# Holding uses back while two fills of "l" turns follow each other in TensorE's attention stream

### What is the reference?

```python
def block(i):
    ...
    rel = jax.nn.relu(jnp.einsum('bthd,bsd->bths', iq_b, ik_f) * (IDX_DIM ** -0.5))
    score = jnp.einsum('bths,bth->bts', rel, iw_b)
    score = jnp.where(admissible[None], score, -jnp.inf)
    _, idx = lax.top_k(score, top_k)
    ...
    logits = jnp.where(valid[:, :, None, :], logits, -jnp.inf)
    p = jax.nn.softmax(logits, axis=-1).astype(v.dtype)
    return jnp.einsum('bthk,btkhd->bthd', p, v_sel)
```

### What was edited?

TensorE's loop issues the fill of turn i+1 and then the use of turn i-1. Now it looks at the three turns after i: if the next is "l", one of the two behind it is "z", and none is "m", it issues no use as long as no more than two are outstanding before turn i. When the condition ends, all that are outstanding up to turn i-1 are issued behind the fill. In a stretch "z z l l z z" the fills of both "l" follow each other, and three uses follow the fill of the next "z".

```diff
         def att_pe():
             pe_fill(0)
+            used = 0
             for i in range(NTURN):
                 if i + 1 < NTURN - 1:
                     pe_fill(i + 1)
-                if i >= 1:
-                    pe_use(i - 1)
+                ahead = [t[0] for t in turns[i + 1:i + 4]]
+                hold = len(ahead) == 3 and ahead[0] == "l" and "z" in ahead[1:] and "m" not in ahead
+                while used < i and not (hold and i - used <= 2):
+                    pe_use(used)
+                    used += 1
             pe_fill(NTURN - 1)
```

### Where does the old version spend its time?

One profiled execution on the slowest core, in us unless ns is written; L12 is line 12 of the kernel. 1 busy time (PEld: TensorE's weight loads), 2 busy tenths in 40 slices (PEclk: granted clock), 3 DMA queues, 4 the chain that ended last, 5 costly groups with the idle time before them and its releaser, 6 DMA issues. The chain is left out here.

```text
span 2848.9 us, 66709 instructions; the slowest of 8 cores (2814.8 to 2848.9 us)
## 1 busy us (share of the span) xinstructions
PE 2370.5 (83%) x24731; PEld 1445.4 (51%) x25008; DVE 1601.8 (56%) x2467; ACT 1652.9 (58%) x2402; POOL 910.8 (32%) x1119
## 2 busy tenths in 40 slices
PE   3799995899945787877878888888865979999999
PEld 2455553788821333333334344444444956666666
DVE  0166884454428998897979887788872111111110
ACT  3344553455435788888888888888852233333332
POOL 0277895344552222032130303112201312222222
PEclk9788997999977999999999999999985589999999
DMA  6434443233210222222323334444446811111110
GB/s 210 166 127 145 168 171 118 77 87 83 52 72 22 71 91 96 105 96 97 120 97 134 126 140 137 140 152 154 160 141 213 304 71 39 38 38 38 38 38 23
DMA packets 95101, 313.10 MB, mean 110 GB/s; under 512 B 11456, under 2 KB 23872, under 8 KB 91584
## 3 DMA queue, kind: packets, MB, share of 16 engines
q1 hardware_dynamic: 90624, 300.42, 30.2%
q0 software_dynamic: 4160, 8.39, 1.7%
HBM read 283.41 MB, written 33.69 MB: 111 GB/s over the span
## 5 line engine op out<-in xcount | busy, mean ns | idle before, releaser
L1340 ACT ACTIVATE Ex<-pp 128x1024 bf16<-128x1024 f32 x544 | 556.4, 1024 | 187.5 <-PE pp L1283 179.7
L1337 ACT ACTIVATE rl<-pp 128x1024 bf16<-128x1024 f32 x544 | 522.7, 1030 | 37.9 <-PE pp L1268 35.3
L1391 DVE SCALAR_TENSOR_TENSOR cmpb<-score,bis,cmpb 128x256 bf16<-128x256 f32 (+15 forms) x162 | 399.8, 2468 | 8.9 <-DVE cmpb L1385 0.5
L1267 PE MATMUL pp<-IKT,iqT 64*128 64x512 bf16 x544 | 212.7, 391 | 96.7 <-ACT Ex L1340 62.5
L478 PE MATMUL pp<-Wp,xT 128*128 128x512 bf16 (+1 forms) x1493 | 272.9, 336 | 6.4 <-issue 2.1
L1276 PE MATMUL pp<-qT,KT 64*128 64x128 bf16 x2176 | 217.1, 221 | 63.5 <-ACT rl L1337 59.8
L1300 PE MATMUL pp<-rl,dgw 128*64 128x512 bf16 x1088 | 230.8, 420 | 44.3 <-DVE score L1351 38.6
L1759 POOL TENSOR_TENSOR aT<-rr 128x512 bf16<-128x512 f32 x128 | 132.5, 1039 | 415.6 <-ACT rr L1726 415.6
L1221 POOL TENSOR_TENSOR smp<-smp,phalf 128x1 f32<-128x1 f32 x16 | 16.9, 1058 | 766.3 <-DVE smp L1370 531.9
L1688 PE MATMUL pp<-x1T,W 128*128 128x128 bf16 x4096 | 235.3, 220 | 27.1 <-ACT rr L1726 27.1
L1283 PE MATMUL pp<-R,Mall 128*128 128x512 bf16 x544 | 213.1, 392 | 42.9 <-issue 27.0
(11 more groups left out here) (225 smaller groups left out, 4107.7 us busy)
## 6 DMA issues: line engine op xcount, KB each, us to landing
V<-V_scr SPq DMA_DIRECT2D x136, 520.0 KB, 4.5
KT<-KT_scr SPq DMA_DIRECT2D x136, 512.0 KB, 3.6
xt<-xb SPq DMA_DIRECT2D x64, 512.0 KB, 4.5
stg<-w_ff SPq DMA_DIRECT2D x32, 1024.0 KB, 6.6
xt<-xo SPq DMA_DIRECT2D x32, 512.0 KB, 3.5
stw<-w_in SPq DMA_DIRECT2D x8, 1572.0 KB, 7.3
V_scr<-Vg SPq DMA_DIRECT2D x16, 520.0 KB, 5.6
wa<-w_ada SPq DMA_DIRECT2D x2, 4096.0 KB, 24.1
```

What stands on the lines that cost most here:

```text
L1337: act.activation(out=rl[zi_of[i] % 3][:], in_=PP[i % 2][:, :], func=AF.Relu).then_inc(a_read, 1)
L1340: act.activation(out=Ex[li_of[i] % 3][:], in_=PP[i % 2][:, :], func=AF.Exp, scale=0.125).then_inc(a_read, 1)
L1391: dve.scalar_tensor_tensor(out=cmpb[:, 0:half], in0=sc[:, 0:half], scalar=bs[:, 0:1], in1=cmpb[:, 0:half], op0=OP.is_ge, op1=OP.add, accum ...
```

### How fast was the old version?

| | |
|---|---|
| time, median of 3 runs (range) | 2830.05 us (2829.63 to 2832.32) |
| time of the profiled execution | 2850.79 us |
| span in its profile, slowest core | 2848.9 us |
| spans of the 8 cores | 2814.8 to 2848.9 us |
| TensorE busy, whole span | 2370.5 us (83%) |
| ScalarE busy, whole span | 1652.9 us (58%) |
| VectorE busy, whole span | 1601.8 us (56%) |
| ScalarE's Exp reads (line 1340), 544 | busy 556.4 us, idle before them 187.5 us |
| ScalarE's Relu reads (line 1337), 544 | busy 522.7 us, idle before them 37.9 us |
| from 1000 to 1200 us, of 200 us | TensorE 161.46, VectorE 179.41, ScalarE 169.76 us, granted clock 0.97 |
| from 1800 to 2000 us, of 200 us | TensorE 173.53, VectorE 166.00, ScalarE 176.75 us, granted clock 1.00 |

### What was predicted before the run?

The prediction took the attention stage to be bound by the loop between TensorE and ScalarE. From 2830 us it added 50 for long "l" runs, took off 8 for pairs and 5 for VectorE: 2867, given as 2865 us, 2838 to 2892.

### What happened to the run time?

New time over old: 1.0094, so slower.

The changed kernel takes 2854.94 us (median of 4 runs, 2852.77 to 2865.32) against 2829.84 us before (4 runs, one more than above): the ratio is 1.0094, with a 95% interval of 1.0068 to 1.012. It is slower by about 25 us. Ratios here and in the experiments compare undisturbed executions alone, and in the sessions of the experiments the medians of all executions, those of the kernel before included, were higher than these. The execution that was profiled took 2856.98 us, with a span of 2855.1 us on its slowest core.

What follows compares the result with a forecast made beforehand.

Steps and rivals of the forecast that it cites:

- the loop between them: Attention stage: TensorE and ScalarE take turns through two PSUM pairs, neither resting long; "l" reads start 1.20 us apart, each lasting 1.02.
- The late read: Runs of four or more "l": the fourth read waits for the first's held product and starts 1.14 us late.
- The cost of a cycle: Each run of four or more "l" loses about 1.0 us, the late read less small savings.
- The count of about 50 long runs: Falling slots, by the order of turns: some 50 runs of four or more "l", costing 50 us in all.
- The loss net of VectorE's share: 50 us lost in long "l" runs, less perhaps 5 us taken up by VectorE's slack and its own waits.
- The gain of the pairs: "zz ll" cycles fall from 4.51 to 4.38 us; over some 40 such cycles, about 8 us gained.
- the burst behind the "z" fill: Three uses land together behind the next "z" fill; the second "z" fill waits, nearly giving back the saved 0.18 us.
- VectorE hides the gain in the rising slots: Rising slots, where VectorE is busy 90%: the pairs' saving brings little.
- The sum: Whole kernel: 2830 + 50 - 8 - 5 = 2867 us.
- The strongest way to the other side: Some 180 pairs save 0.25 us each and the ring wait proves short: 2785 us; faster by over 0.2% given 0.12.

### Why the prediction of a slower kernel was right, and where its terms were off

The main cause of the loss is a ring of three buffers. The change holds back uses (head sums of "z" turns, value products of "l" turns) while two "l" fills follow each other. Where the list of turns has four or more "l" in a row, three value products are then outstanding at once. ScalarE's next Exp read needs the buffer (Ex) of the oldest, and the change has put that product behind a "z" fill which itself waits for the read before. It happens 48 times, ScalarE waits 47.8 us for it (0.8 us before), and the cycle of four "l" and two "z" turns goes from 6.80 to 7.69 us. With this part of the change alone the attention stage took 38.3 us longer (1.0114 of the time of before, 1.0051 to 1.0177). With the whole change and a fourth buffer, which takes away this wait and leaves every held use in place, the kernel took 0.9917 (0.9881 to 0.9953) of the time of before, where the change took 1.0094 (1.0068 to 1.012). The fourth buffer without the hold gave 0.9996 (0.9966 to 1.0026), nothing.

Point by point:

- That TensorE and ScalarE are bound by the loop between them held. The loop has little slack on either side, so 0.98 us of wait on one read came out as 0.89 us per cycle.
- The late read was forecast at 1.14 us, from a latency of 0.3, a "z" fill of 0.32, a product of 0.36 and a start of 0.16 us. It measured 0.98 us, in places 1.1. The terms were too long by 0.16 us because the "z" fill began 0.15 us behind the third read (ends at 1650.76, fill at 1650.91), where 0.3 us had been taken. The 0.3 us was TensorE's idle time ahead of two fills of the kernel before (0.31 and 0.28 us), which starts with the end of TensorE's own work and not with the end of the read. The "z" fill of the first, at 1502.15, came 0.15 us behind its read, which was done at 1502.00 (row below); only the second, an "l" fill at 1503.18, came 0.26 us behind its Relu read.

```profile
1500.98 1.02 ACT L1340 ACTIVATE Ex<-pp 128x1024 bf16<-128x1024 f32 x1 [0.18 <-PE pp L1283]
```

- The cost of a cycle was forecast at 1.0 us and measured 0.89 us. The count of about 50 long runs was near; it is 48.
- The loss net of VectorE's share was forecast at 50 - 5 = 45 us and is 38.3 us in the stage with the hold kept for long runs alone, 0.80 us per long run. At 0.89 us each it would be 42.7 us, so 4.4 us came back. That VectorE took them up, as the forecast had it for its 5 us, is not shown.
- The gain of the pairs was mis-sized, and this is the step that missed. A pair is two "l" turns between "z" turns. The gain was forecast as about 40 pairs at 0.13 us and little from the rest, 8 us in all. With the hold kept for pairs alone the stage took 17.4 us less (the kernel 0.9924 of before, 0.9895 to 0.9954). There are 140 such pairs, and a free cycle went from 4.37 to 4.16 us, 0.21 us. One term that made the forecast saving too small is the burst behind the "z" fill. It was taken as 0.32 + 2 x 0.34 + 0.36 = 1.36 us and measured 1.23 us (1656.20 to the next fill at 1657.43): the head sums of two turns, back to back, take 0.56 us (1656.52 to 1657.08), less than twice the 0.34 us of one turn's between fills.
- That VectorE hides the gain in the rising slots (those whose number of key groups grows) was right for the first of them and wrong for the rest. Up to the fourth finished slot 31 held pairs brought 0.3 us. From there to the eighth 86 pairs brought 14.4 us on one core (488.9 to 474.5 us; 12.1 us in the median of the eight), 0.14 to 0.17 us each, most of the saving. The forecast rested on VectorE's busy share from 1000 to 1200 us, 90%, a window that lies across the fourth finished slot (1123.8 us on core 1). The share over the whole of each stretch, 83% and 84%, doesn't tell them apart. What does is a wait: TensorE's head sums waited 37.8 us for VectorE to copy scores up to the fourth slot, and 3.6 us from there to the eighth.
- The sum, +45 - 8 = +37 us, stood against +21.5 us in the stage and +25 us in the whole time. Both terms erred towards a slower kernel, the loss by 6.7 us and the gain by 9.4 us. That the total came nearer to the forecast than the stage did is luck. The other 3.5 us lie outside the stage and within the spread of runs and cores: the change's own four executions span 12.5 us, and in one profile of the kernel before the stage began between 804 and 835 us depending on the core. No cause is claimed for them.
- The strongest way to the other side was a kernel at 2785 us, with 0.25 us saved at each of 180 pairs, 45 us, and a short wait for the ring. The saving was there, at 17.4 us; the wait was not short.

### What carries over to other kernels?

Before a consumer on an in-order engine is deferred, count how many of its inputs can be outstanding at the longest run in the schedule, not at the usual one, and compare this with the ring: here a run of two "l" needs no more than three buffers and a run of four needs a fourth, and with the change in place that buffer took the kernel from 1.0094 to 0.9917 of the time of before. The same change can be split by the kind of work held back; here one half was worth -17.4 us and the other +38.3 us, and their sum is within 0.6 us of the whole change (+21.5 us). A busy share of an engine over 80% did not say whether it would swallow a saving; the time that others waited for it did. A deferred use that is due had better not stand behind an instruction that waits for another engine; no run here put the due product ahead of the "z" fill, so what that would have saved is open.

### What did the runs show of the hardware that was not expected?

Head sums issued back to back took 0.28 us a turn (two turns in 0.56 us), against 0.34 us for one turn that stood between fills. Why is not shown. And a "z" fill that waited for an Exp read began 0.15 us after the read's recorded end (1650.76 to 1650.91), half of what the forecast took.

That a read doesn't wait for a burst to end was counted on, and it held: of 24 matmuls of value products that ran from 1651.24 to 1652.14, the first eight free the buffer, and the read started at 1651.75, 0.51 us after the first of them began.
